# An eight-core encoder kernel: the weight ring has 12 chunks in place of 14, and there are 8 gather buffers in place of 7

### Which function is being tuned?

```python
for l in range(DEPTH):                                   # 2
    mod = c_act @ ada_w[l] + ada_b[l]                    # 1024 x 6144
    sh1, sc1, g1, sh2, sc2, g2 = jnp.split(mod, 6, axis=-1)
    h = _modulate(_rmsnorm(x, norm1_g[l]), sh1, sc1)
    z = h @ w_in[l] + b_in[l]                            # 1024 x 5120
    ...                                                  # conv (31 taps), LayerNorm, pooling
    x = x + g1[:, None, :] * (y @ w_out[l] + b_out[l])
    h = _modulate(_rmsnorm(x, norm2_g[l]), sh2, sc2)
    x = x + g2[:, None, :] * _peer(h, peer_wq[l], peer_keys[l], peer_u[l], peer_v[l])

def _peer(...):                                          # per token
    q = (ht @ wq).reshape(T, 8, 2, 128)
    s = einsum("thpk,hpnk->thpn", q, keys)               # top 16 of each half, then 16 of 256
    u_sel = u_tab[expert]                                # 8 heads x 16 experts, rows of 1024
    v_sel = v_tab[expert]
    act = gelu(einsum("thkd,td->thk", u_sel, ht))
    return einsum("thk,thkd->td", gw * act, v_sel)
```

### What was edited?

The two constants are changed. Both regions are SBUF of 8 KB a partition for each chunk or buffer; 21 of them become 20.

```diff
@@ -47,8 +47,8 @@
 CHUNK = 2048
-RING = 14
-GBUF = 7
+RING = 12
+GBUF = 8
 NWZ = 4
```

### What does the profiler show before the change?

How to read it: one execution, slowest core, us unless ns; L and a number is a source line. 1 busy time by engine, 2 the same in 40 slices (tenths; PEclk the granted TensorE clock), 3 DMA queues, 4 the chain that set the end, 5 groups by cost and what they waited for, 6 DMA issues and landing times.

```text
span 692.0 us, 6989 instructions; the slowest of 8 cores (690.0 to 692.0 us)
## 1 busy us (share of the span) xinstructions
PE 456.6 (66%) x2516; PEld 168.0 (24%) x2516; DVE 269.9 (39%) x585; ACT 134.1 (19%) x439; POOL 113.7 (16%) x147
## 2 busy tenths in 40 slices
PE   0578999786870476576546664668995454675765
PEld 0233333332340121121112111123342222231221
DVE  0024775211279232332223323334393255443333
ACT  1201012500111121121111211223035102222222
POOL 1000005000003121232112321310031003232220
PEclk9977888686665686798887988889997676796555
DMA  8999999999999999999999999999999999999994
GB/s 261 328 349 329 345 340 344 341 344 334 345 344 346 341 336 330 349 337 340 328 345 344 340 341 333 339 336 331 344 340 338 336 347 333 345 330 337 338 337 148
DMA packets 25387, 229.97 MB, mean 332 GB/s; under 512 B 2821, under 2 KB 2950, under 8 KB 3338
## 3 DMA queue, kind: packets, MB, share of 16 engines
q1 hardware_dynamic: 11528, 130.17, 54.7%
q0 software_dynamic: 13680, 98.57, 42.6%
q10 hardware_dynamic: 146, 0.80, 0.4%
HBM read 229.39 MB, written 0.13 MB: 332 GB/s over the span
## 4 chain that ended last, share of the span: by engine, by line
DMA 59%; PE 26%; DVE 6%; issue 3%; ACT 3%; POOL 1%; DVEq 1%; SPq 0%; ACTq 0%; POOLq 0%
DMA gather<-in_experts,idx 41%; DMA ring<-in_weights 16%; PE ps L968 16%; PE ps L1136 4%; PE ps L929 3%; DMA inputs<-in_inputs 2%; DVE product L868 2%; PE ps L983 1%; POOL gather L444 1%; PE ps L1115 1%; PE ps L1056 1%; DVE red L647 1%; ACT wz L599 1%; ACT rows_sb L508 0%; ACT acts L592 0%
## 5 line engine op out<-in xcount | busy, mean ns | idle before, releaser
L868 DVE SCALAR_TENSOR_TENSOR product<-gather,ps 128x1024 f32<-128x1024 f32 x94 | 114.8, 1221 | 224.7 <-DMA gather<-in_experts,idx 217.6
L1136 PE MATMUL ps<-gather,wz 128*32 128x256 f32 (+1 forms) x504 | 113.1, 654 | 122.4 <-ACT wz L599 122.3
L968 PE MATMUL ps<-ring,gather 128*32 128x256 f32 (+2 forms) x768 | 164.9, 599 | 28.6 <-DMA ring<-in_weights 17.3
L444 POOL DMA_INDIRECT gather<-in_experts,idx x93 | 87.3, 939 | 386.8 <-PE ps L1136 243.0
L1115 PE MATMUL ps<-h_rows,sel 128*128 128x512 f32 x188 | 87.8, 559 | 0.0
L968 PEld LDWEIGHTS ps<-ring,gather 128*32 128x32 f32 (+2 forms) x768 | 57.0, 152 | 124.8 <-issue 96.8
L592 ACT ACTIVATE acts<-dots 128x1 f32<-128x1 f32 x94 | 19.1, 203 | 282.0 <-DVE product L868 282.0
L929 PE MATMUL ps<-ring,c_act 128*32 128x256 f32 x768 | 60.4, 456 | 4.1 <-DMA ring<-in_weights 4.1
L1136 PEld LDWEIGHTS ps<-gather,wz 128*32 128x32 f32 (+1 forms) x504 | 20.1, 143 | 173.4 <-ACT wz L599 169.5
L1115 PEld LDWEIGHTS ps<-h_rows,sel 128*128 128x128 f32 x188 | 36.3, 240 | 74.4 <-ACT sel L579 38.1
L508 ACT ACTIVATE rows_sb<-ps 128x512 f32<-128x512 f32 (+2 forms) x21 | 12.3, 586 | 164.6 <-PE ps L968 160.1
(11 more groups left out here) (142 smaller groups left out, 234.1 us busy)
## 6 DMA issues: line engine op xcount, KB each, us to landing
ring<-in_weights SPq DMA_DIRECT2D x45, 2048.0 KB, 32.9
ring<-in_weights SPq DMA_DIRECT2D x34, 1024.0 KB, 16.4
gather<-in_experts,idx POOLq DMA_INDIRECT x93, 21.8
inputs<-in_inputs ACTq DMA_DIRECT2D x1, 776.0 KB, 15.8
out_x<-gather SPq DMA_DIRECT2D x1, 128.0 KB, 1.7
gather<-in_experts,idx_single POOLq DMA_INDIRECT x2, 17.3
product<-in_lines ACTq DMA_DIRECT2D x1, 1.4 KB
product<-in_rows SPq DMA_DIRECT2D x1, 8.0 KB
```

The source lines that it names most:

```text
L444: pool.indirect_dma_start(gather[:, n % GBUF, :], None, experts[l][:, :], bass.IndirectOffsetOnAxis(ap=idx[:, half, pair:pair + 1], axis=0 ...
L868: dve.scalar_tensor_tensor(product[:, 0, :].rearrange("p (b n) -> p b n", b=2), gather[:, n % GBUF, 0:D].rearrange("p (b n) -> p b n", b=2 ...
L968: last = pe.matmul(ps[part * count:(part + 1) * count, bank, 0:width], src[:, k, at_:at_ + count], ring[:, slot, w:w + width], start=(k == 0),
L1136: last = pe.matmul(ps[q * s:(q + 1) * s, V_BANK, 0:width], wz[:, n % NWZ, 63 - col:63 - col + s], gather[:, n % GBUF, D + q * width:D + (q ...
```

### What were the times without the change?

| | |
|---|---|
| median of 3 runs | 694.64 us |
| the profiled execution | 693.77 us |
| its span on the slowest core | 692.0 us (cores 690.0 to 692.0) |
| TensorE busy | 456.6 us, 66% |
| VectorE busy | 269.9 us, 39% |
| weights moved (q1) | 130.17 MB, 54.7% of 16 engines' span |
| gathers moved (q0) | 98.57 MB, 42.6% |
| SyncE waiting for the second scores (line 361) | 22.3 us, once |

### What was expected?

DMA transfers were taken to bound the kernel nearly everywhere. The 694.6 us before plus 0.4 us lost near 205 us, with nothing for the eighth buffer and the other effects cancelling, gave 695.0 us, range 692.8 to 697.5 us.

### Faster or slower?

Slower: a run takes 0.61% more time than it did.

The change makes the kernel slower: 699.21 us (median of 11 runs, 698.30 to 701.01) against 695.10 us for the kernel before (median of 11 runs beside them). The ratio is 1.0061, with a 95% interval of 1.005 to 1.0073, so about 4.2 us (3.5 to 5.1).

What follows compares the result with a forecast made beforehand.

Steps and rivals of the forecast that it cites:

- transfers bound the kernel: Nearly everywhere, 40 to 680 us: DMA share 0.99 to 1.00; bytes unchanged, so only dry engines or their rate move the end.
- the thin place: Near 205 us: the ring's next transfer, issued at 205.1 us, waits for the second scores; the backlog ends about 206.5 us.
- the refill comes just in time: At 205.1 us: 1.4 us to spare for the refill's start-up; 0 to 1.5 us lost, likeliest 0.4 us.
- fewer weights held ahead cost nothing elsewhere: Outside the thin place: first layer's gathers end earlier, the next layer waits longer for weights, and the two cancel.
- each side is 6 us: First layer's gathers end some 6 us earlier; the next layer waits 6 us longer for weights.
- the eighth gather buffer gives nothing: Gather stages: one more gather deepens a queue already keeping the engines at 0.99, so no gain was counted.
- the strongest way to the other side: Gather stages: eight gathers in flight raise the rate 1%, saving 3.8 us, giving 690.8 us; called unlikely.

### Why was the prediction wrong?

The main cause: with 12 chunks the DMA engines run dry near 205 us, in the first layer's routing, and nothing later gives that time back. The transfer that refills the place of the keys must wait for the second scores, and with the shorter ring one 2 MB transfer less is queued ahead of it. The kernel took 699.21 us against 695.10 us, ratio 1.0061 (1.005 to 1.0073). With the first layer's keys moved one chunk later, which keeps one more 2 MB transfer in the queue there, the changed kernel took 695.06 us, ratio 0.9999 (0.9987 to 1.0011). With one transfer of the old kernel held until the second scores, it took 698.61 us, ratio 1.0046 (1.003 to 1.0063). Removing the dry spell removed the loss; making one brought most or all of it.

**That transfers bound the kernel, and only a dry spell or another rate can move the end: right.** Bytes and packets are the same, and outside 195 to 215 us the DMA share (1.00) and the rate (342 and 338 GB/s) are those of before. The missing share in 196:216 is 3.5 us in the mean of the eight cores, and their mean span is 3.5 us longer.

**That the thin place is near 205 us, since the refill of the keys' place waits for the second scores: right.** On the core forecast for, the last transfer ahead of it landed at 206.5 us, to the tenth as worked out (212.7 - 6.2 us), and the refill was issued at 205.2 us.

**That the refill comes just in time, with 1.4 us to spare and a likeliest loss of 0.4 us (0 to 1.5 us): wrong, and this is the step that failed.** That term measured 4.0 us on the same core and 5.8 us on the slowest. The landing of the last transfer was taken for the moment at which the queue is empty. It is the moment at which the last of 16 engines is done. On that core the mean share was 0.72 in 200:202, 0.33 in 202:204 and 0.08 in 204:206, so some engines were idle from 200 us on and two thirds of them, on average, in 202:204, long before the landing at 206.5 us. That makes 3.7 us of the term. Of these, about 0.9 us lie between the issue of the refill (205.2 us) and its first packets; that alone would have fitted into the 1.4 us. The forecast also looked at one core, though the time is that of the slowest: in the profile of the changed kernel the refill goes out between 202.7 and 207.4 us by core (201.3 to 205.1 us before), and the core of 207.4 us has the longest span. There the last transfer had landed before the refill was issued, at 206.8 us, and no packet started in 207:209, so here the start-up did cost time, at least 1.6 us. A queue whose last landing is only 1.4 us behind the refill should have been read as several microseconds lost.

**That fewer weights held ahead cost nothing elsewhere, because what the first layer's gathers gain the second layer's mixer waits longer: right in its outcome; that each side is 6 us was not shown.** On core 6 the first layer's last gather is issued at 447.7 us in place of 455.4 us (part of this is the eighth buffer). The chain of waits then has a wait for weights in the second layer that was not there before, and its last long one ends at 540.52 + 35.45 = 576.0 us, where it ended at 533.02 + 39.41 = 572.4 us. The kernel after, core 6 (start, duration, what):

```profile
502.91 17.31 DMA ring<-in_weights
540.52 35.45 DMA ring<-in_weights
586.73 20.05 DMA gather<-in_experts,idx
```

The kernel before, core 6:

```profile
533.02 39.41 DMA ring<-in_weights
```

The kernel with 12 chunks, 8 buffers and the keys moved, core 0:

```profile
508.42 24.49 DMA ring<-in_weights
537.81 35.08 DMA ring<-in_weights
```

The new wait of 17.3 or 24.5 us is there in both kernels with 12 chunks and 8 buffers. But without the dry spell the second ends at 572.9 us, as before, so the wait costs nothing by itself, long as it looks. The 3.6 us between 576.0 and 572.4 us fit the dip near 200 us, carried along: core 6's span is 3.7 us longer.

**That the eighth gather buffer gives nothing: no gain was seen, and a loss is not excluded.** With the dry spell removed, 12 chunks and 8 buffers run as fast as 14 and 7 (0.9999), and the rate behind 215 us stays 338 GB/s; the gain of 3.8 us, which the forecast named as the strongest way to the other side (eight gathers in flight raise the rate by 1%), did not come. With the ring at 12 chunks and the buffers left at 7 the kernel took 697.75 us, ratio 1.0041 (1.0026 to 1.0055). That interval overlaps that of the full change, but four of the five runs are below the lowest of the 11 runs of the full change (698.30 us), so about 1.5 us of the loss may need the buffer. What differs in the profiles is the time of the refill: 202.7 to 207.4 us by core with the full change (204.9 us in the mean), 200.9 to 204.6 us with the buffers left at 7 (202.9 us in the mean). The later it is, the longer the engines can be dry. The granted TensorE clock was also lower with the full change, 0.761 in the mean of its 11 runs against 0.780 in the mean of those five. The refill is issued before the first gather (205.2 and 207.5 us on core 6), so gathers in flight do not explain why it was later. Why the refill was later, and whether by the buffer or by the clock, was not settled.

### What carries over to other kernels?

In this kernel, whose DMA engines are hardly ever idle, the prefetch ring's size mattered only where a refill was held up by something other than the stream's own pace. In one like it, find the longest such hold and subtract what the ring loses from the backlog at its end. Count that backlog as gone several microseconds before the last landing (here the share fell from 200 us on, with the landing at 206.5 us), and look at every core. Where the margin is thin, reordering the chunk that holds the refill can be worth as much as two chunks of memory (here 695.06 us with 12 chunks and the new order). A long new wait in the chain is no loss by itself: look at when it ends.

### What did the runs show of the hardware?

The 16 DMA engines, fed by the same queue of 2 MB transfers, ran out of work over a stretch of about 5 us: on one core the share was 1.00 in 198:200, 0.72 in 200:202, 0.33 in 202:204 and 0.08 in 204:206, with the last landing at 206.5 us.

A transfer issued to idle engines did not start at once. On the slowest core of the changed kernel it was issued at 207.4 us, and no packet started in 207:209.

The Trainium skill (DMA: Bandwidth & Descriptors, section "Anatomy of one DMA — SWDGE (gpsimd) path") fits a fixed cost of about 2.0 us to a DMA for its setup and completion together, on the path of DMAs that GpSimd issues. The ring's transfers are issued by SyncE, and no run here measures that sum for them; a cost of this size does not account for a share that falls from 200 us on with the landing at 206.5 us.
